# Half-block sums of the last six input blocks on VectorE, two adaLN units straight on TensorE, router logits on array strips

**Profile.** One profiled execution on the slowest core, in us unless ns is written; L12 is line 12 of the kernel. 1 busy time (PEld: TensorE's weight loads), 2 busy tenths in 40 slices (PEclk: granted clock), 3 DMA queues, 4 the chain that ended last, 5 costly groups with the idle time before them and its releaser, 6 DMA issues. The chain is left out here.

```text
span 1678.2 us, 19694 instructions
## 1 busy us (share of the span) xinstructions
PE 1481.8 (88%) x7462; PEld 862.3 (51%) x7462; DVE 941.0 (56%) x1467; ACT 462.1 (28%) x946; POOL 363.2 (22%) x295
## 2 busy tenths in 40 slices
PE   4999999999997999799995999759978999959895
PEld 2555558787776777544553343324434554433341
DVE  4669989898883667355425211134546663463125
ACT  4132113000006677422211111124215663110001
POOL 1232334333323685412100100011000000001001
PEclk8999999999997999899996999979988999979998
DMA  9546655656666999653424899664004002758994
GB/s 345 180 151 207 226 182 199 238 213 238 213 217 197 306 284 256 250 187 114 160 90 192 320 397 418 258 224 177 13 9 94 2 0 84 305 201 337 420 396 163
DMA packets 166175, 355.07 MB, mean 212 GB/s; under 512 B 17041, under 2 KB 107489, under 8 KB 147265
## 3 DMA queue, kind: packets, MB, share of 16 engines
q1 hardware_dynamic: 144520, 278.31, 47.8%
q0 software_dynamic: 16288, 58.12, 9.1%
q10 hardware_dynamic: 5273, 17.38, 2.6%
HBM read 297.72 MB, written 56.05 MB: 211 GB/s over the span
## 5 line engine op out<-in xcount | busy, mean ns | idle before, releaser
L2608 PE MATMUL ex_ps_gu<-room,ex_xT 128*32 128x512 f32 x1472 | 169.8, 612 | 10.3 <-DMA room<-in_moe_w_up_dram 5.2
L2026 PE MATMUL po_ps_y<-room,po_yT 128*128 128x512 f32 x320 | 140.8, 598 | 2.0 <-DVE po_n L1925 2.0
L698 PE MATMUL ie_pq<-room,aT_even 128*128 128x256 f32 x576 | 130.2, 384 | 2.0 <-POOL room L842 2.0
L698 PEld LDWEIGHTS ie_pq<-room,aT_even 128*128 128x128 f32 x576 | 110.6, 193 | 21.1 <-issue 3.3
L2608 PEld LDWEIGHTS ex_ps_gu<-room,ex_xT 128*32 128x32 f32 x1472 | 56.8, 113 | 115.6 <-issue 110.4
L694 PE MATMUL ie_pq<-aT_even,room 128*128 128x384 f32 x320 | 108.3, 486 | 0.0
L2759 DVE TENSOR_TENSOR ex_hid<-ex_hid,ex_ps_gu 128x256 f32<-128x256 f32 x25 | 10.5, 422 | 163.8 <-ACT ex_hid L2706 163.8
L2026 PEld LDWEIGHTS po_ps_y<-room,po_yT 128*128 128x128 f32 x320 | 60.6, 192 | 75.1 <-issue 72.9
L2633 PE MATMUL ex_ps_d<-room,ex_hT 128*32 128x512 f32 x736 | 83.7, 594 | 4.7 <-DVE ex_hT L2763 3.2
L1111 DVE SCALAR_TENSOR_TENSOR room<-room,ccol 128x2048 f32<-128x2048 f32 x28 | 82.3, 2940 | 0.0
L1111 DVE SCALAR_TENSOR_TENSOR xzo<-room,ccol,xzo 128x2048 f32<-128x2048 f32 x28 | 79.8, 2852 | 0.0
(11 more groups left out here) (535 smaller groups left out, 2709.6 us busy)
## 6 DMA issues: line engine op xcount, KB each, us to landing
room<-in_ada_w_dram SPq DMA_DIRECT2D x37, 1024.0 KB, 5.1
room<-in_moe_w_gate_dram SPq DMA_DIRECT2D x33, 1024.0 KB, 11.7
room<-in_moe_w_up_dram SPq DMA_DIRECT2D x33, 1024.0 KB, 14.3
room<-in_moe_w_down_dram SPq DMA_DIRECT2D x33, 1024.0 KB, 13.7
room<-in_ev_w_in_dram SPq DMA_DIRECT2D x6, 2048.0 KB, 12.6
room<-ac_rows SPq DMA_DIRECT2D x12, 1024.0 KB, 6.5
y<-ex_y ACTq DMA_DIRECT2D x24, 512.0 KB, 8.4
room<-in_ev_w_in_dram SPq DMA_DIRECT2D x10, 1024.0 KB, 6.0
```

Of the source, the lines that this page charges most:

```text
L698: ins = nc.tensor.matmul(to[:, T * 2 * P:(T + 1) * 2 * P], x[:, k, T * P:(T + 1) * P], w[:, k, :], start=(k == 0), stop=(k == KH - 1))
L2026: last = nc.tensor.matmul(ps_y[:, c * BANK:(c + 1) * BANK], yT[n % 2][:, k, :] if even else kit.oT[:, k, n * P:(n + 1) * P], (w[:, k] if e ...
L2608: last = MM(ps_gu[s][rows, :, :], xT[s][:, k, rows], wgu[slot[q]][:, :, k, :], start=(k == 0), stop=(k == KD - 1))
```

**Timings so far.**

- median of 3 runs: 1678.41 us (1675.86 to 1678.69)
- the profiled execution's own time, span: 1679.96 us, 1678.2 us
- granted TensorE clock, mean over the span: 0.94
- TensorE matmuls busy: 1481.8 us (88%)
- VectorE busy: 941.0 us (56%)
- ScalarE busy: 462.1 us (28%)
- GpSimd busy: 363.2 us (22%)

**Reference program.**

```python
def adaln(cond, w, b):                       # for c and for c_ctx; 6 vectors of 1024 a layer
    m = cond @ w + b
    return [t[:, None, :] for t in jnp.split(m, 6, axis=-1)]

def recurrent_heads(u, ...):                 # u = a @ w_in, the even in-projection
    conv_in, z, v, o, dt_raw, ig_raw, fg_raw = _split(u, EVEN_SPLITS)   # conv 2560, z, v, o 1024 each
    conv_out = jax.nn.silu(dwconv(conv_in, conv_w, conv_b))
    ...

def hier_moe(h, w_group, w_expert, ...):     # router: 4 + 16 logits a token
    p_group = jax.nn.softmax(t @ w_group, axis=-1)
    e_logits = (t @ w_expert).reshape(-1, N_GROUPS, EXPERTS_PER_GROUP)
    ...
```

**Change tried.** Five things change. The four weight sums of the six z, v, o blocks move from GpSimd to VectorE (those of the pair units stay). Two adaLN units instead of one go through TensorE directly, one slot of each in every pair unit from 2 to 9, with the slots loaded as four quarters into new places; VectorE keeps three units, 24 slots instead of 32, four in each block, and TensorE sums three. The PSUM regions are dealt anew (rings of four banks and of three double banks). The wait for the stored adaLN rows moves from the end of this stage into the next. The logits are computed with the scaled router weights (padded to 32 columns) as the stationary side on four 32-column strips of the array, 128 columns moving; ScalarE copies the strips to SBUF, and one more product with a 0/1 matrix adds the four and turns the result. The semaphores of the first out-projection are also retired in the first expert stage.

```diff
-    ADA_SLOTS = (len(ADA_ORDER) - 1) * KD
+    DIRECT = 2
+    ADA_SLOTS = (len(ADA_ORDER) - DIRECT) * KD
...
+        direct_acc = [ada_acc, pq[:, 6 * BANK:7 * BANK]]
...
-        RING, ZRING = (0, 1, 2, 3, 6), 3
+        RING, ZRING = 4, (2, 4, 0)
...
-                sp.dma_start(direct_w, ada_rows(0, q - 2)).then_inc(direct_loaded, 16)
+                for v in range(DIRECT):
+                    if q > 2:
+
+                        sp.wait_ge(direct_read[v], q - 2)
+                    elif v:
+                        sp.wait_ge(tail_ready, 1)
+                    rows = ada_rows(v, q - 2)
+                    for j in range(4):
+                        sp.dma_start(direct_w[v][j], rows[:, j * BANK:(j + 1) * BANK]).then_inc(direct_loaded[v], 16)
...
-            Z_AT = {5: 2, 11: 3, 16: 4, 22: 5}
+            Z_AT = {4: 2, 8: 3, 12: 4, 16: 5}
...
-            sp.wait_ge(mod_stored, 128)
...
-            SUMS = {(PAIRS + 1, 3, 0): 1, (PAIRS + 2, 6, 0): 2, (PAIRS + 4, 2, 0): 3, (LAST, 5, 0): 4}
+            SUMS = {(PAIRS + 1, 5, 2): 2, (PAIRS + 3, 5, 2): 3, (LAST, 5, 0): 4}
...
                 p7(q)
+                if 2 <= q < PAIRS:
+                    direct(q - 2, 0)
                 p4(q)
...
                 if 2 <= q < PAIRS:
-                    direct(q - 2)
+                    direct(q - 2, 1)
                 p5(q)
...
             for q in range(UNITS):
-                if q > PAIRS:
-                    store12(q - 1)
-                s1(q)
-                if q < LAST:
-                    s3(q + 1)
...
+                if q < PAIRS:
+                    TT(*s1(pool, q)).then_inc(s1_ready, 1)
+                    TT(*s3(pool, q + 1)).then_inc(s3_ready, 1)
+                    TT(*s4(pool, q)).then_inc(s4_ready, 1)
...
+                    TT(*s2(pool, q + 1)).then_inc(s2_ready, 1)
+                else:
+                    if q > PAIRS:
+                        store12(q - 1)
                     store21(q)
...
-                some(1)
+                some(1)
+                TT(*s1(dve, q)).then_inc(s1_ready, 1)
+                some(1)
                 u2(q)
+                if q < LAST:
+                    TT(*s3(dve, q + 1)).then_inc(s3_ready, 1)
                 some(1)
                 u3(q)
...
+                c21(q)
...
                 some(1)
...
+                c11(q)
+                TT(*s4(dve, q)).then_inc(s4_ready, 1)
+                if q < LAST:
+                    TT(*s2(dve, q + 1)).then_inc(s2_ready, 1)
...
+            sp.wait_ge(kit.mod_stored, 128)
...
                 for k in range(KD):
-                    last = nc.tensor.matmul(ps_r[:, 0:20], tT[:, k, :], wrs[s][:, k, :], start=(k == 0), stop=(k == KD - 1))
-                last.then_inc(logits_done, 1)
+                    j = k % 4
+                    last = nc.tensor.matmul(ps_s[32 * j:32 * j + 32, 0:P], wrs[s][:, k, :], tT[:, k, :], start=(k < 4), stop=(k >= 4))
+                last.then_inc(strips_done, 1)
+
+            def fold_logits(n):
+                pe.wait_ge(strips_out, n + 1)
+                if n:
+
+                    pe.wait_ge(logits_out, n)
+                nc.tensor.matmul(ps_r[:, 0:20], strips, fold, start=True, stop=True).then_inc(logits_done, 1)
...
+                kit.retire("po0_", kit.t_stored)
```

More of the change, by code:

```diff
@@ L387, in phase_in_even @@
         packS, packM, stage22 = (late[:, j * TOK:(j + 1) * TOK] for j in range(3))
-        direct_w = late[:, 0:ADA_W]
         under = [kit.rows[:, a * (NT + 1) * D:(a + 1) * (NT + 1) * D] for a in range(2)]
@@ L407, in phase_in_even @@
         mixed_w = sb("mixed_w", [P, KH * 2 * P])
+        direct_w = [[late[:, j * BANK:(j + 1) * BANK] for j in range(4)],
+                    [kit.tokS[:, :, :].rearrange("p t c -> p (t c)")[:, 0:BANK], kit.tokM[:, :, :].rearrange("p t c -> p (t c)")[:, 0:BANK],
+                     w_tail[:, :, :].rearrange("p k n -> p (k n)")[:, 0:BANK], mixed_w[:, KH * P:KH * 2 * P]]]
         pq = st.enter_context(nc.psum_tensor("ie_pq", [P, 8 * BANK], F32))
@@ L429, in phase_in_even @@
         ada_loaded, ada_step = [S(f"ada_loaded{s}") for s in range(3)], S("ada_step")
-        direct_loaded, direct_read = S("direct_loaded"), S("direct_read")
+        direct_loaded, direct_read = [S(f"direct_loaded{v}") for v in range(DIRECT)], [S(f"direct_read{v}") for v in range(DIRECT)]
         ada_summed, ada_taken = S("ada_summed"), S("ada_taken")
-        bias_loaded, mod_stored, m_turned, mcol_ready, scaled = S("bias_loaded"), S("mod_stored"), S("m_turned"), S("mcol_ready"), S("scaled")
+        kit.mod_stored = mod_stored = kit.sem("mod_stored")
+        bias_loaded, m_turned, mcol_ready, scaled = S("bias_loaded"), S("m_turned"), S("mcol_ready"), S("scaled")
         z_loaded = [S(f"z_loaded{h}") for h in range(2)]
@@ L455, in times_stored @@
             return 16 * len([i for i in places if i <= q and i % 2 == q % 2])
-        RING, ZRING = (0, 1, 2, 3, 6), 3
+        RING, ZRING = 4, (2, 4, 0)
         def region(q, m):
             if q < PAIRS:
-                b = RING[(7 * q + m) % len(RING)] * BANK
+                b = (7 * q + m) % RING * BANK
                 return pq[:, b:b + TH]
-            b = (7 * (q - PAIRS) + m) % ZRING * 2 * BANK
+            b = ZRING[(7 * (q - PAIRS) + m) % len(ZRING)] * BANK
             return pq[:, b:b + TOK]
@@ L471, in wait_region @@
             if q < PAIRS:
-                user, m0 = divmod(7 * q + m - len(RING), 7)
+                user, m0 = divmod(7 * q + m - RING, 7)
                 if user < 0:
@@ L475, in wait_region @@
             else:
-                z, m0 = divmod(7 * (q - PAIRS) + m - ZRING, 7)
+                z, m0 = divmod(7 * (q - PAIRS) + m - len(ZRING), 7)
                 user = PAIRS + z
@@ L479, in wait_region @@
                     if m == 0:
-                        pe.wait_ge(u3_taken, PAIRS)
                         pe.wait_ge(c21_taken, PAIRS)
+                        pe.wait_ge(c11_taken, PAIRS)
                     elif m == 1:
-                        pe.wait_ge(c11_taken, PAIRS)
+                        pe.wait_ge(tok_ready, 2 * len(TURNED))
+                        pe.wait_ge(tail_taken, 1)
+                    else:
                         pe.wait_ge(c22_taken, PAIRS)
                         pe.wait_ge(u4_taken, PAIRS)
-                    else:
-                        pe.wait_ge(tok_ready, 2 * len(TURNED))
-                        pe.wait_ge(tail_taken, 1)
+                        pe.wait_ge(c12_taken, PAIRS)
                     return
@@ L593, in gates, with s3, s2, s1 @@
             yield
+        def s3(eng, q):
+            a11, a12, a21, a22, s2 = weights(q)
+            if q < PAIRS:
+                eng.wait_ge(w_loaded[q % 2], q // 2 * 16 + 16)
+            else:
+                eng.wait_ge(z_loaded[q % 2], (q - PAIRS) // 2 * 16 + 16)
+            return a21, a11, a21, ALU.subtract
+        def s2(eng, q):
+            a11, a12, a21, a22, s2 = weights(q)
+            eng.wait_ge(s3_ready, q + 1)
+            if q:
+                eng.wait_ge(p6_done, q)
+                eng.wait_ge(s4_ready, q)
+            return s2, a22, a21, ALU.subtract
+        def s1(eng, q):
+            a11, a12, a21, a22, s2 = weights(q)
+            eng.wait_ge(s2_ready, q + 1)
+            eng.wait_ge(p1_done, q + 1)
+            return a11, a11, s2, ALU.add
+        def s4(eng, q):
+            a11, a12, a21, a22, s2 = weights(q)
+            eng.wait_ge(s2_ready, q + 1)
+            eng.wait_ge(p2_done, q + 1)
+            return a12, a12, s2, ALU.subtract
         block = st.enter_context(nc.Block(no_gpsimd_drain=True))
@@ L618, in _ @@
                     sp.dma_start(y_rows[:, at[i - 1]:at[i], 4 * h + s, :], zeros.unsqueeze(1).to_broadcast([P, at[i] - at[i - 1], BANK // 4])).then_inc(y_cleared, 16)
-                if q > 2:
-                    sp.wait_ge(direct_read, q - 2)
-                sp.dma_start(direct_w, ada_rows(0, q - 2)).then_inc(direct_loaded, 16)
+                for v in range(DIRECT):
[6 more added lines that the diff above has]
+                        sp.dma_start(direct_w[v][j], rows[:, j * BANK:(j + 1) * BANK]).then_inc(direct_loaded[v], 16)
             def load_ada(n):
-                sp.dma_start(ada_w[n % 3], ada_rows(1 + n // KD, n % KD)).then_inc(ada_loaded[n % 3], 16)
+                sp.dma_start(ada_w[n % 3], ada_rows(DIRECT + n // KD, n % KD)).then_inc(ada_loaded[n % 3], 16)
             def load_z(b):
@@ L748, in turn, with direct @@
                 last.then_inc(turned, 1)
-            def direct(k):
-                pe.wait_ge(direct_loaded, 16 * (k + 1))
-                ada_slot(nc, ada_acc, kit.ccol, k, direct_w).then_inc(direct_read, 1)
+            def direct(k, v):
+                pe.wait_ge(direct_loaded[v], 64 * (k + 1))
+                for j in range(4):
+                    last = nc.tensor.matmul(direct_acc[v][32 * j:32 * j + 32, :], kit.ccol[:, k, :], direct_w[v][j], start=(k == 0), stop=(k == KD - 1))
```

(117 more changed lines are left out.)

**Effect.** The kernel now needs 1.6% less time.

The kernel after takes 1653.13 us, the median of 4 runs (1651.84 to 1655.8), against 1678.55 us (1675.86 to 1680.27, 4 runs): a ratio of 0.9844 with a 95% interval of 0.9821 to 0.9867, 25.4 us faster.

A forecast was written before the change was run, and what follows sets the result against it. TensorE's work and waits were taken to set the time in pair units and blocks. Blocks -12, pair units +8, logits -3, moved wait -1 gave -8, so 1670 us, range 1659 to 1681.

The forecast's parts named there:

- The stall in the first block: In the first z, v, o block, TensorE was expected to wait about 8 us, for an eviction and then a weight sum.
- VectorE's own balance: VectorE was to lose eight slots, 37 us, and gain 22 sums, 26 us, keeping slack except in the first block.
- The lost clock: In the blocks, TensorE loses about 1.3 us of clock after each slot wait; some 5 us would be regained.
- The pair units: Eight more direct slots, 1.0 us each on TensorE, were to cost the pair units 8 us.
- The wait moved from the stage's end: Moving this wait out of the stage's end was counted as a gain of 1 us.
- The logits: A tile's logits fall from 1.86 to 1.3 us, less about 2 us for a longer chain: 3 us gained.
- The strongest way to the other side: VectorE's late sums make TensorE wait 3 us or more in every block beyond the first: about 1684 us; slower given 0.16.

**Why the prediction was right in direction and a third of the size.**

The main cause of the 25.4 us is that in the six z, v, o blocks TensorE no longer waits for VectorE, nor runs at a lower clock behind such waits: the blocks went from 250.8 to 224.8 us, and took 224.8 us in two more profiled runs that leave this stage's products and sums as they are after the change. A block is seven products of 5.18 us on TensorE, 36.3 us, and the partition sums come on top. Before, VectorE was busy for 221.5 us in the six blocks, 36.9 us a block, and TensorE reached each of the four partition sums 2.4 to 3.5 us before VectorE had finished the slots that it adds up. After, VectorE has 176.7 us, 29.4 us a block, and finishes those slots 1.3 to 4.8 us before the sum begins.

Either half of the change alone nearly does this. With the second adaLN unit on TensorE and the weight sums still on GpSimd, VectorE had 173.6 us, the blocks took 226.3 us and the kernel 1656.5 us. With the weight sums on VectorE and all 32 slots kept, it had 210.2 us, the blocks took 233.5 us and the kernel 1662.6 us, without the 9.5 us that the extra direct slots cost the pair units. The two gains, 24.5 and 17.3 us in the blocks, do not add up to more than 26.0: once TensorE's waits are gone, less work on VectorE is worth nothing more there.

That it was VectorE's amount of work, and not the places of the partition sums in TensorE's order, is argued and not shown. VectorE was idle for 29 of the 250.8 us before; and with only the weight sums moved, three waits of 1.3 to 2.3 us still came although VectorE had 35.0 us of work a block, less than TensorE. The unit's move also leaves three partition sums and spaces them further apart. No run moved them alone; with waits of at most 3.5 us, a sum one product (5.2 us) later in TensorE's order would by estimate have found its slots finished.

Point by point:

- **The stall in the first block, the step that failed.** The prediction expected the blocks to gain 20 us and took 8 of them back: in the first block two slots and a weight sum now stand before VectorE's second eviction, and TensorE was to wait there. There was no wait at all. The start of 270.5 us in the row of the slots was read as the first slot; it is the second. The first slot has no running sum to add and stands in a line of its own, on another operation: in the kernel before it began at 264.5 us, 5.4 us into the block, and its two halves take 1.28 us each when undisturbed, not 2.35. The timeline of VectorE after, where the first block begins at 268.43 us:

```profile
273.83 1.28 DVE L1120 TENSOR_SCALAR xzo<-room,ccol 128x2048 f32<-128x2048 f32 x1
...
281.88 0.95 DVE L1042 TENSOR_TENSOR ie_stage<-room,ie_pq 128x768 f32<-128x768 f32 x1
...
295.86 1.22 DVE L1181 TENSOR_TENSOR room<-room,ie_mixed_w 128x1024 f32<-128x1024 f32 x1
```

  The second eviction is at 281.88 us and s4, the weight sum that the block's last product needs, at 295.86, while that product begins at 299.51: 2.4 us in hand.

- **VectorE's own balance was mis-sized.** The prediction gave it 37 us less for the slots and 26 us more for the sums, 11 us net; it lost 45 us. The sums were right (1.22 us each, 1.2 estimated). The slots were priced at their minimum, 2.33 us, though the maximum in the same row was 4.8: GpSimd sums held up 18 of the 56 slot instructions, by 31 us in all (means of 2852 and 2940 ns over the 56, less 2.35 us). This did not set the time by itself, since slots were held up in the same way when only the unit had moved and the blocks still took 226.3 us; when only the weight sums moved, the 31 us are what paid for their 27.

- **The lost clock was half counted.** The prediction counted the waits (12.0 us) and the slow products behind them (about 5 us forecast, 4.1 measured). But the partition sums ran slow too, at a granted clock of 0.50 to 0.57: 3.3 to 3.6 us each before, 1.85 after. The prediction priced the removed sum at 3.6 us and left the other three there; before, the four took 13.4 us in all, and after, the three that are left take 5.6, so 7.8 less. With the waits at 14.1 us, one of 2.05 us for a GpSimd sum among them, that is 14.1 + 7.8 + 4.1 = 26.0 us.

- **The pair units** lost 9.5 us for 8 forecast; the eight extra direct slots take about 1.0 us each, and 1.5 us more are not accounted for. TensorE's waits in these units are the same before and after (4.9 us for GpSimd sums), so the smaller ring of PSUM banks shows no cost. With the same code in these units the other profiled runs took 216.5 to 216.7 us, against 215.0 after.

- **The wait moved from the stage's end** was worth about 3 us, for 1 forecast (the gap varies: 7.8 us in the run that kept the old wait and moved only the weight sums): the gap to the next stage's first product is 6.1 us before, 3.2 after, and 6.9 with that wait alone put back.

- **The logits** show no gain, for 3 us forecast. The products of a tile fell from 1.86 to 0.64 us, more than estimated, but a copy on ScalarE and a fold now stand behind the last tile of each layer. With the old logits put back, the two out-projections took 0.7 us longer by VectorE's last eviction and 0.7 us less by TensorE's last product, while runs of the same code differ by up to 2.5 us.

- **The strongest way to the other side**, VectorE holding the sums behind late slots and weight blocks, did not come: the blocks show no wait.

The direction came out right for the reasons given, the waits and the clock behind them. The forecast fell short because one loss of 8 us did not come and about 6 us of the blocks' gain were not counted; the other three terms together took about 2.5 us of that back.

What stays open: 8.5 us of the difference between the two profiled executions lie behind the next stage's start, and no part of the change is shown to cause them. Kernels with the same code there took 1152.8 to 1159.2 us for this part (1153.7 after), and the one that differs from before only in the weight sums took 1159.3, against 1162.2 before. The last expert stage was 2.7 to 6.9 us shorter than before in every other profiled run, also in the one where its code is unchanged. Much of the 8.5 us can thus be the difference of single executions. The shown terms add up to 26.0 + 2.9 - 9.5 = 19.4 us, so about 6 us of the measured 25.4 remain without a shown cause.

**What to carry to other kernels.**

Where one engine feeds another block by block, add up the busy time of each in one block before pricing a change, and ask how late the awaited work is: here VectorE had 36.9 us of work beside TensorE's 36.3 and was 2.4 to 3.5 us late, so that either relief took out most of the waits, and the two did not add up. Price an instruction by the mean in the stretch, and let a maximum of twice the minimum ask what ran beside it; and price a wait of TensorE with all that runs slower behind it, the instruction that waited included. Where a row gives the first start of a group, look whether the first item has a line of its own.

**What the runs showed of the hardware.**

- VectorE operations on SBUF that met a running GpSimd sum waited until it ended, and then took about their usual time: 18 slot instructions, 2.35 us long when undisturbed, ended 2.14 to 2.16 us behind a GpSimd sum, and the longest took 4809 ns. With GpSimd's sums gone, 42 such instructions lay within 2343 to 2354 ns. One SBUF input was enough for a `TENSOR_SCALAR` (3.39 us instead of 1.28), but an addition of a PSUM and an SBUF input at 302.44 us took its usual 0.68 us in the middle of a GpSimd sum. It goes both ways: GpSimd sums that began during a slot ended 2.2 us behind the slot.
- The cost of a wait on TensorE is not its length. In the kernel before, waits of 2.4 to 3.5 us before the partition sums were followed by sums of 3.3 to 3.6 us, at a granted clock of 0.50 to 0.57; with the weight sums alone moved, waits of 1.3 to 2.3 us were followed by sums of 1.85 us at 1.00. The length alone does not decide it: before, eight products behind a wait of 2.05 us took 3.68 us, at 0.54, where eight otherwise take 1.89.
- Sixteen products with a 32-column stationary side and 128 columns moving, spread over four strips, took 0.64 us. The Trainium skill, page "TensorE: Matmul & The Clock Gate", section "Part 3: Packing small matmuls — row/col tiling", says that matmuls in different tiles of the array can run at the same time. The trace agrees: eight products with a full-width stationary side and 128 columns moving took 1.04 us, 0.13 us each, against 0.04 on the strips.
